# The gate groups beside the long convolutions as split products, paced by chunk

**Trace summary.** One profiled execution on the slowest core, in us unless ns is written; L12 is line 12 of the kernel. 1 busy time (PEld: TensorE's weight loads), 2 busy tenths in 40 slices (PEclk: granted clock), 3 DMA queues, 4 the chain that ended last, 5 costly groups with the idle time before them and its releaser, 6 DMA issues.

```text
span 4430.6 us, 70104 instructions
## 1 busy us (share of the span) xinstructions
PE 4114.4 (93%) x27936; PEld 3631.5 (82%) x27936; DVE 2739.0 (62%) x5225; ACT 1719.1 (39%) x3208; POOL 137.0 (3%) x148
## 2 busy tenths in 40 slices
PE   8988788999999999998979988889999998999998
PEld 7534368999999888898978888888656998999998
DVE  5667765765665565638656777775434757655654
ACT  4243344544444422225433343432001445444443
POOL 0000000000000000000011111220000000000000
PEclk9989889999999999989999999999889999999999
DMA  6732234656666587846732222224324645656553
GB/s 187 237 114 74 72 95 146 192 187 187 186 189 207 153 263 253 264 126 204 220 96 68 63 67 57 63 59 121 101 74 124 221 153 162 190 186 186 186 186 124
DMA packets 383157, 669.44 MB, mean 151 GB/s; under 512 B 43986, under 2 KB 77523, under 8 KB 382317
## 3 DMA queue, kind: packets, MB, share of 16 engines
q1 hardware_dynamic: 329280, 597.83, 44.1%
q10 hardware_dynamic: 53548, 67.12, 4.6%
HBM read 634.82 MB, written 29.41 MB: 150 GB/s over the span
## 4 chain that ended last, share of the span: by engine, by line
PE 52%; DVE 9%; issue 2%; ACT 2%; ACTq 1%; POOL 0%; DMA 0%; DVEq 0%; POOLq 0%
PE acc L600 9%; PE acc L602 9%; PE acc L601 9%; PE acc L642 7%; PE bank L1940 2%; PE bank L1931 2%; PE bank L600 2%; PE bank L601 2%; PE bank L602 2%; PE bank L1938 1%; PE bank L2429 1%; PE acc L1736 1%; ACT weights_hi L560 1%; DVE weights_lo L575 1%; DVE arena L1770 1%
## 5 line engine op out<-in xcount | busy, mean ns | idle before, releaser
L575 DVE TENSOR_TENSOR weights_lo<-weights_ring,weights_hi 128x512 fp32r<-128x512 f32 x1664 | 1132.0, 691 | 917.1 <-ACT weights_hi L560 914.7
L560 ACT ACTIVATE weights_hi<-weights_ring 128x512 fp32r<-128x512 f32 x1664 | 1029.6, 628 | 1171.3 <-PE acc L602 942.5
L601 PE MATMUL acc<-arena_halves,weights_hi 128*128 128x256 f32 (+2 forms) x3584 | 1044.5, 291 | 0.0
L600 PE MATMUL acc<-arena_halves,weights_lo 128*128 128x256 f32 (+1 forms) x3392 | 992.3, 293 | 28.4 <-DVE weights_lo L575 19.5
L602 PE MATMUL acc<-arena_halves,weights_hi 128*128 128x256 f32 (+1 forms) x3392 | 988.2, 291 | 0.0
L600 PE MATMUL acc<-moving_halves,weights_lo 128*128 128x256 f32 (+1 forms) x2816 | 793.4, 282 | 53.4 <-DVE weights_lo L575 52.3
L602 PE MATMUL acc<-moving_halves,weights_hi 128*128 128x256 f32 (+1 forms) x2816 | 787.0, 279 | 0.0
L601 PE MATMUL acc<-moving_halves,weights_hi 128*128 128x256 f32 x2624 | 731.8, 279 | 0.0
L601 PEld LDWEIGHTS acc<-arena_halves,weights_hi 128*128 128x128 f32 x3584 | 676.7, 189 | 15.2 <-issue 0.5
L600 PEld LDWEIGHTS acc<-arena_halves,weights_lo 128*128 128x128 f32 x3392 | 644.2, 190 | 47.0 <-DVE weights_lo L575 19.0
L602 PEld LDWEIGHTS acc<-arena_halves,weights_hi 128*128 128x128 f32 x3392 | 644.3, 190 | 14.7
(11 more groups left out here) (475 smaller groups left out, 4910.2 us busy)
## 6 DMA issues: line engine op xcount, KB each, us to landing
weights_ring<-in_w_in SPq DMA_DIRECT2D x624, 256.0 KB, 3.0
weights_ring<-in_w_ff SPq DMA_DIRECT2D x512, 256.0 KB, 3.0
weights_ring<-in_w_ada SPq DMA_DIRECT2D x384, 256.0 KB, 3.1
weights_ring<-in_w_up SPq DMA_DIRECT2D x256, 256.0 KB, 3.0
weights_ring<-in_w_down SPq DMA_DIRECT2D x256, 256.0 KB, 3.3
weights_ring<-in_w_out SPq DMA_DIRECT2D x128, 256.0 KB, 3.2
weights_ring<-in_w_branch SPq DMA_DIRECT2D x96, 256.0 KB, 3.4
s_state<-arena ACTq DMA_DIRECT2D x36, 256.0 KB, 2.6
```

Of the source, the lines that this page charges most:

```text
L560: a.activation(whi, k.slot(g.ring[kc]), ACT.Copy).then_inc(*s.made("scalar_done", "high", n))
L575: v.tensor_tensor(wlo, k.slot(g.ring[kc]), whi.bitcast(F32), ALU.subtract).then_inc(*s.made("vector_done", "low", n))
L600: pe.matmul(g.out[m], wlo[:, cols], xhi, start=first, stop=False, skip_group_check=g.shared)
L601: pe.matmul(g.out[m], whi[:, cols], xlo, start=False, stop=False, skip_group_check=g.shared)
```

**Starting point.**

| | before |
|---|---|
| time, median of 3 runs (lowest to highest) | 4436.04 us (4430.94 to 4437.92) |
| span of the profiled execution | 4430.6 us |
| busy: PE, PEld | 4114.4 us (93%), 3631.5 us (82%) |
| busy: DVE, ACT, POOL | 2739.0 us (62%), 1719.1 us (39%), 137.0 us (3%) |
| mean granted TensorE clock | 0.958 |
| HBM over the span | 150 GB/s |

**Computes.**

```python
def _fft_long_conv(u, h_fwd, h_bwd, skip):
    L = u.shape[1]
    kfull = jnp.concatenate([h_fwd, jnp.zeros_like(h_fwd[:1]), h_bwd[:0:-1]], axis=0)
    uf = jnp.fft.rfft(u.astype(jnp.float32), n=2 * L, axis=1)
    kf = jnp.fft.rfft(kfull.astype(jnp.float32), n=2 * L, axis=0)
    y = jnp.fft.irfft(uf * kf[None], n=2 * L, axis=1)[:, :L]
    return (y + u.astype(jnp.float32) * skip).astype(u.dtype)

def _hyena(hh, conv_w, conv_b, filt_params, skip, is_grid):
    L = hh.shape[1]
    filt = _hyena_filters(L, *filt_params)
    z = _short_conv(hh, conv_w, is_grid) + conv_b
    v, *gates = jnp.split(z, HY_ORDER + 1, axis=-1)
    y = v
    for n, gate in enumerate(gates):
        y = gate * _fft_long_conv(y, filt[:, n, 0], filt[:, n, 1], skip[n])
    return y
...
    parts = _split(u @ lp["w_in"], IN_SIZES)
...
    gate = jax.nn.sigmoid(gate_in.reshape(bsz, L, N_BRANCH, D_MODEL))
    y = jnp.sum(gate * proj, axis=2) @ lp["w_out"]
```

**Change tried.** Gate groups 6 to 11 become split groups, with operand halves held in the memory of `mixed` and `level_masks` (high) and `moving` (low). All three engines go through them with the loops of the other split groups, and a `Hyena` object gives out the steps of the convolution before chunks, by a list of places (in chunks); TensorE's steps come four chunks earlier than those of the other two. The plain copies out of PSUM (after the transpositions and after the transforms) move from VectorE to ScalarE, the second skip row and taps are loaded as soon as the spectrum is made, and the gates are stored seven chunks into the next group instead of two.

```diff
--- before.py
+++ after.py
@@ -273,6 +273,8 @@
         with nc.sbuf_tensor("moving_halves", [P, KD, 512], F32R) as self.xin_r:
             pass
         self.xin = sb("moving", KD, 512)
+        with nc.sbuf_tensor("mixed_halves", [P, 16, T], F32R) as mix_r:
+            pass
         self.mix = sb("mixed", 16, T)
         self.rstd = sb("rstd", L)
         self.mods = sb("mods", 96, 2)
@@ -284,7 +286,10 @@
         with nc.sbuf_tensor("arena_halves", [P, ARENA], F32R) as self.arena_r:
             pass
         self.arena = sb("arena", ARENA)
+        with nc.sbuf_tensor("level_halves", [P, 14, T], F32R) as level_r:
+            pass
         self.level_own = sb("level_masks", 7, 512)
+        self.x3_hi = [mix_r[:, kc, :] if kc < 12 else level_r[:, kc - 12, :] for kc in range(KD)]
         masks = self.c("masks").rearrange("p (r l t) -> p r l t", r=2, l=7)
         self.masks = [masks[:, r] for r in range(2)]
         self.upto = [self.c("upto")[:, P * r:P * r + P] for r in range(2)]
@@ -449,8 +454,10 @@
         whole = dict(whole=lambda kc: self.xin[:, kc, 0:T])
         for n in range(11, 13):
             read(n, **whole)
-        for n in range(12):
+        for n in range(6):
             gates(n, **whole)
+        for n in range(6, 12):
+            gates(n, high=lambda kc: self.x3_hi[kc], low=lambda kc: self.xin_r[:, kc, 0:T])
         for b in range(3):
             for n in range(4):
                 add("w_branch", 4 * b + n, io["w_branch%d" % b], n, 8, T, merge_branch,
@@ -558,8 +565,8 @@
             if n >= k.HALVES:
                 a.wait_ge(*s.at("halves_used", n - k.HALVES))
             a.activation(whi, k.slot(g.ring[kc]), ACT.Copy).then_inc(*s.made("scalar_done", "high", n))
-            if i and 2 <= kc < 7:
-                evacuate_scalar(k, groups[i - 1], kc - 2)
+            if i and kc - behind(groups[i - 1]) in range(5):
+                evacuate_scalar(k, groups[i - 1], kc - behind(groups[i - 1]))
     for m in range(5):
         evacuate_scalar(k, groups[-1], m)
 
@@ -574,8 +581,8 @@
             v.wait_ge(*s.at("high", n))
             v.tensor_tensor(wlo, k.slot(g.ring[kc]), whi.bitcast(F32), ALU.subtract).then_inc(*s.made("vector_done", "low", n))
             s.mark("vector_done", "ring_free", g.ring[kc])
-            if i and 2 <= kc < 7:
-                evacuate_vector(k, groups[i - 1], kc - 2)
+            if i and kc - behind(groups[i - 1]) in range(5):
+                evacuate_vector(k, groups[i - 1], kc - behind(groups[i - 1]))
             for column, c in after.get((g.index, kc), ()) if g.name == "w_in2a" else ():
                 modulation_column(k, column, c)
     for m in range(5):
@@ -662,14 +669,17 @@
 def summed(g, m):
     return "summed", g.name, g.index, m | 1 if g.shared else m
 
+def behind(g):
+    return 7 if g.evacuate is store_gates else 2
+
 def evacuate_vector(k, g, m):
-    if g.evacuate not in (store_state, store_read):
+    if g.evacuate not in (store_state, store_read, store_gates):
         g.evacuate(k, g, m)
 
 def evacuate_scalar(k, g, m):
     if g.evacuate is squared_relu:
         square_high(k, g, m)
-    elif g.evacuate in (store_state, store_read):
+    elif g.evacuate in (store_state, store_read, store_gates):
         g.evacuate(k, g, m)
     elif g.evacuate is keep_gate:
         gate_scalar(k, g, m)
@@ -2331,15 +2341,23 @@
     for c in range(24):
         if c < 17:
             hyena_raw(k, c + 7)
-        yield
+        if c >= 2:
+            hyena_kept(k, c - 2)
+        yield
+    hyena_kept(k, 22)
+    hyena_kept(k, 23)
     for n in range(2):
         a.wait_ge(*s.at("hy_reduced", n))
         a.activation(h64, h64, ACT.Sin).then_inc(*s.made("scalar_done", "hy_sin", n))
         yield
     barrier(k, "scalar", "hy_filter")
+    hyena_row(k, 0)
     for n in range(2):
-        hyena_row(k, n)
-        for _ in range(27):
+        yield from convolve_scalar(k, n)
+        if n == 0:
+            a.wait_ge(*s.at("hy_spectrum", n))
+            hyena_row(k, 1)
+        for _ in range(4):
             yield
         barrier(k, "scalar", "hyena%d" % n)
     for _ in range(8):
@@ -2385,11 +2403,7 @@
             v.wait_ge(*s.at("hy_t", c - 8))
         conv_vector(k, k.hy_y[c % 8], k.hy_raw[c % 8], lambda j: taps[:, j, c:c + 1], 4, k.p("hy_conv_b")[:, c:c + 1])
         s.mark("vector_done", "hy_conv", c)
-        if c >= 2:
-            hyena_kept(k, c - 2)
-        yield
-    hyena_kept(k, 22)
-    hyena_kept(k, 23)
+        yield
     for n, bias in enumerate(("hy_b1", "hy_b2")):
         v.wait_ge(*s.at("hy_hidden", n))
         serial(k, v.tensor_scalar(h64, k.bank[0][0:64, 0:T], k.p(bias)[0:64, :], None, ALU.add, ALU.bypass))
@@ -2409,10 +2423,10 @@
         yield
 
 def hyena_kept(k, c):
-    v, s = k.nc.vector, k.s
-    v.wait_ge(*s.at("hy_t", c))
-    copy(k, k.hz[:, :, P * c:P * c + P], k.bank[c % 4][:, 0:T].rearrange("p (j t) -> p j t", j=2)).then_inc(
-        *s.made("vector_done", "hy_z", c))
+    a, s = k.nc.scalar, k.s
+    a.wait_ge(*s.at("hy_t", c))
+    a.activation(k.hz[:, :, P * c:P * c + P], k.bank[c % 4][:, 0:T].rearrange("p (j t) -> p j t", j=2), ACT.Copy).then_inc(
+        *s.made("scalar_done", "hy_z", c))
 
 def matrices(k):
     return [k.mats[:, i, :].rearrange("p (a b) -> p a b", a=2) for i in range(4)]
@@ -2430,15 +2444,31 @@
             mm.then_inc(*s.made("tensor_done", "hy_" + name, n, m, half))
             yield
 
-def transform_vector(k, n, name, dst, following):
-    v, s = k.nc.vector, k.s
+def transform_scalar(k, n, name, dst, following):
+    a, s = k.nc.scalar, k.s
     for m in range(2):
         for half in range(2):
-            v.wait_ge(*s.at("hy_" + name, n, m, half))
-            v.tensor_copy(half_of(dst, m, half), k.bank[2 * m + half][:, :]).then_inc(*s.made("vector_done"))
+            a.wait_ge(*s.at("hy_" + name, n, m, half))
+            a.activation(half_of(dst, m, half), k.bank[2 * m + half][:, :], ACT.Copy).then_inc(*s.made("scalar_done"))
             for f in following:
-                s.mark("vector_done", "hy_bank", n, f, 2 * m + half)
+                s.mark("scalar_done", "hy_bank", n, f, 2 * m + half)
             yield
+
+def convolve_scalar(k, n):
+    a, s = k.nc.scalar, k.s
+    for _ in range(4):
+        yield
+    yield from transform_scalar(k, n, "kr", k.kr, ["ki"])
+    yield from transform_scalar(k, n, "ki", k.ki, ["last", "ur"])
+    for half in range(2):
+        a.wait_ge(*s.at("hy_last", n, half))
+        a.activation(k.ki[0:1, 0, 512 * half:512 * half + 512], k.bank[half][0:1, :], ACT.Copy).then_inc(*s.made("scalar_done"))
+        s.marks["hy_bank", n, "ur", half] = ("scalar_done", s.value["scalar_done"])
+        yield
+    yield from transform_scalar(k, n, "ur", k.hs, ["ui"])
+    yield from transform_scalar(k, n, "ui", k.hd, [])
+    s.mark("scalar_done", "hy_transformed", n)
+    yield
 
 def convolve_tensor(k, n):
     pe, s, h64 = k.nc.tensor, k.s, k.hidden[0:64, :]
@@ -2494,17 +2524,10 @@
     v.tensor_tensor(hs[0:1, 0, :], hs[0:1, 0, :], row, ALU.add).then_inc(*s.made("vector_done", "hy_sum_difference", n))
     for b in range(4):
         s.mark("vector_done", "hy_bank", n, "kr", b)
-    yield from transform_vector(k, n, "kr", kr, ["ki"])
-    yield from transform_vector(k, n, "ki", ki, ["last", "ur"])
-    for half in range(2):
-        v.wait_ge(*s.at("hy_last", n, half))
-        v.tensor_copy(ki[0:1, 0, 512 * half:512 * half + 512], k.bank[half][0:1, :]).then_inc(*s.made("vector_done"))
-        s.marks["hy_bank", n, "ur", half] = ("vector_done", s.value["vector_done"])
+    for _ in range(18):
         yield
     ur, ui, tmp = hs, hd, k.w3
-    yield from transform_vector(k, n, "ur", ur, ["ui"])
-    yield from transform_vector(k, n, "ui", ui, [])
-    v.wait_ge(*s.now("vector_done"))
+    v.wait_ge(*s.at("hy_transformed", n))
     serial(k, v.tensor_tensor(tmp, ui, ki, ALU.mult))
     serial(k, v.tensor_copy(row, tmp[0:1, 0, :]))
     serial(k, v.memset(tmp[0:1, 0, :], 0.0))
@@ -2522,16 +2545,54 @@
             v.tensor_tensor(half_of(z, m, half), k.bank[2 * m + half][:, :], gate, ALU.mult).then_inc(*s.made("vector_done"))
             yield
 
-def hyena_shares():
-
-    convolution = [1, 1, 1, 9] + [1.6] * 18 + [19] + [0] * 4
-    shares = [16] + [2] * 24 + [6, 11] + 2 * convolution + [1] * 8
-    shares[53] = 6
-    return shares
-
-def hyena2(k, me, hyena, whole):
-    beside(hyena(k), hyena_shares(), [(whole(k, g), 36) for g in k.some("gates", *range(6, 12))])
-    barrier(k, me, "hyena")
+def hyena_steps():
+
+    convolution = [0.6, 0.6, 0.6, 8] + [0.4] * 18 + [13] + [0] * 4
+    shares = [10] + [1.5] * 24 + [5, 8] + 2 * convolution
+    at = [90 * sum(shares[:i + 1]) / sum(shares) for i in range(len(shares))]
+    return at + [6 * KD - 4 + c / 2 for c in range(8)]
+
+class Hyena:
+
+    def __init__(self, strand, ahead=0):
+        self.strand, self.at, self.given, self.ahead = strand, hyena_steps(), 0, ahead
+
```

(42 more changed lines are left out.)

**Predicted.** Around the long convolutions TensorE was taken to set the time. Savings of 42 us against 57 us of costs gave +15, less some 5 us of old waits: 4446 us, range 4410 to 4475.

**After the run.** Change in run time: +0.30%.

The change made the kernel a little slower: 4447.22 us (median; 4427.50 to 4465.68) against 4434.65 us (4427.07 to 4444.00), a ratio of 1.0030 with a 95% interval of 1.0019 to 1.0041, some 13 us. The span of the profiled execution is 4457.4 us, 10 us over its median, and 10 of its 27 us over the one before had come about ahead of the stage that was changed, in code that is the same; so the two traces are compared within the stage.

What follows compares the result with a forecast made beforehand.

Steps and rivals of the forecast that it cites:

- A split chunk costs 1.34 us instead of 1.73 us, so 96 chunks save 37 us: TensorE's gate groups: twelve records a split chunk against eight a whole one, 96 x 0.39 = 37 us off.
- The earlier load of the second skip row saves its 5 us wait: Long convolutions: loading the second skip row earlier takes off the 5 us wait for it.
- At the spectrum product VectorE works 16.5 us without a break, TensorE has four chunks, and stands for 11 us, twice: Two long convolutions: TensorE has about 5.4 us of chunks during VectorE's spectrum product, then stands about 11 us each: +22.
- The window products leave 4 us more, twice: Long convolutions: two window products, 4.6 us on VectorE, leave TensorE some 4 us more standing in each: +8.
- The short convolutions become VectorE's, +17 us: Short convolutions: VectorE needs 2.2 us a channel against 1.5 us of TensorE, 24 x 0.7 = +17.
- the start and the filter, +5 us: The start and the filter's chain were put at +5 us.
- Moving the copies to ScalarE takes no: Copies out of PSUM: moving them to ScalarE takes no time off TensorE.
- The clock, +5 us: TensorE after standstills: as much half clock (0.50) as before or more, +5 us.
- Some 5 us of old waits go: Old waits: some 5 us of them come off the sum of +15 us.
- The rivals: Experiments' other explanations for the loss: ScalarE (copies, high halves, issues), the pacing, or the clock; no chance given.

**Why the prediction was right, and where its terms were off.**

The prediction was 4446 us, 10 us more than before, and 4447 us were measured, 13 us more. The main cause is the one it named: the low halves of the weights for the split gate groups are made on VectorE, in program order with the convolution's own work. So TensorE waits for low halves behind each long run of that work, and it waits for that work behind the low halves. With the low halves left out for five of the six groups, and everything else of the change kept, the kernel took 4387.27 us on a chip on which the kernel before took 4423.48 us: by the ratios to the kernel before (0.9925 against 1.0030) 46 us less than with them.

The ledger by the runs: the copies on ScalarE and the early row, with the gate groups whole, took 19 us off; splitting the groups without waiting for low halves a further 14 us (ratios 0.9957 and 0.9925, a difference that its intervals barely tell from none); waiting for the low halves put 46 us on. That is +13 us. The steps hang together: what the first took off is in part lost again in the third, as the early row shows below.

- *A split chunk costs 1.34 us instead of 1.73 us, so 96 chunks save 37 us.* The price was right, the saving was not. Between the kernel with whole groups and early row and the one without low halves TensorE's busy time in the stage fell by 35 us (298.6 to 263.4), but the stage by only 22 us (321.0 to 299.3), and the measured times by 14 us. A product that is cheaper on TensorE also comes sooner to the waits that had lain under it: 7.4 us for the spectrum, where it was 1 us. The Trainium skill, "FP8 and Floating Point Precision", section "TensorE Precision Notes", says that a true fp32 product takes four passes through the array. The trace agrees: one column block of a whole chunk takes 0.43 us (1.73 / 4) and one fp32r matmul of a split chunk 0.11 us (1.34 / 12), 3.9 times less.
- *The earlier load of the second skip row saves its 5 us wait.* In the changed kernel it did not. TensorE waited 7.6 us for skip rows before (1.8 and 5.8) and 5.6 us after: the wait of the second convolution went, and that of the first grew, for a cause that stays open. With the gate groups left whole, the early row and the copies on ScalarE saved 19 us together; there the tap products behind the row, the convolution's first, took 18.9 us with their chunks instead of 30.5 us, because 24 us at half clock had gone as well. In the changed kernel the second convolution's tap products were back at half clock for some 16 us.
- *At the spectrum product VectorE works 16.5 us without a break, TensorE has four chunks, and stands for 11 us, twice.* The trace shows 12.2 us, twice. With four of the six large passes left out the standstill fell to about 3 us, TensorE's idle time in the stage by 20 us, and the time by 29 us, give or take 8 (expected 18).
- *The window products leave 4 us more, twice.* The trace shows 5.9 us, twice, and the size was luck: by the forecast's own reckoning four chunks, 5.4 us, would have covered 4.6 us of VectorE. TensorE does not run out of low halves there, it waits for the products, which VectorE reaches only behind the low halves ahead of them. With the low halves left out beside the long convolutions alone, all four standstills went and the time fell by 35 us. The four together are 36 us, but 7.4 us of wait for the spectrum came in their place, and in the traces 12 us of the gain are busy time at a lower clock.
- *The short convolutions become VectorE's, +17 us; the start and the filter, +5 us.* By the traces TensorE's idle time up to the first tap product rose by 17.5 us (11.9 to 29.4), of which 4 are the first skip row: 14 us for both terms, where 22 were put. With the low halves left out in the short convolutions and the filter alone the idle time there fell to 17.1 us and the kernel's time by 13 us, give or take 8.
- *Moving the copies to ScalarE takes nothing off TensorE.* With the copies put back on VectorE in the changed kernel the ratio was 1.0036, against 1.0030.
- *The clock, +5 us.* It was not tried by itself. By the traces TensorE's busy time fell by 31 us (309.9 to 279.0), where 37 us were saved by price; the 6 us between them go with the lower clock (0.90 and 0.89 in the two long convolutions before, 0.87 and 0.84 after).
- *Some 5 us of old waits go.* The traces do not show it, but for the 2 us of the skip rows.

In the prediction's own terms the two traces read: TensorE's busy time -31 us, where -37 + 5 were forecast, and its idle time +50 us (26.7 to 76.3), where +42 were (52 of new waits, less 5 for the row and 5 of old waits). The mechanism was right, and each term was within some 8 us of its measure. That the total came out within 1 us is luck: the stage grew by 19 us in these traces and the time by 13 us, the difference of the times has itself an interval of 5 us to either side, and the short convolutions, put too dear, stand against standstills put too cheap and waits that did not go.

The rivals: had ScalarE alone or the pacing alone held the time, leaving the low halves out would have changed nothing, since ScalarE's work stayed at 102 us in the stage and the pacing was the same; had the copies on ScalarE been at fault, the kernel with whole groups and those copies would have been slower, and it was 19 us faster. The clock is no rival but a part of the cost: with the low halves left out the stage lost 40 us of idle time and 16 us of busy time for the same products. Another pacing of the convolution's steps among the chunks was not tried.

**What to carry to other kernels.**

When a product is changed so that it needs an operand from another engine, look up the longest unbroken run of other work in that engine's program and set it against the buffered chunks: here 16.5 us against four chunks of 1.34 us left 12.2 us of standstill. Then look the other way, at what stands behind the operands in that program: here the window products came late by 5.9 us, on an engine that was busy for half of the stage. A product that needs only its weights is dearer on TensorE, and yet can fill such gaps: here the groups left whole, with the copies and the early row, gave 0.9957 of the time before, and the split ones 1.0030. And compare TensorE's busy time for the same products between two runs, not only its idle time: here it differed by 16 us, by the clock.

**What the hardware showed.**

What idle time costs in clock cannot be read off its length. In the kernel before, after 5.8 us of idle time, the clock stayed at 1.2 GHz (0.50) for some 24 us, although the records show TensorE busy all the while with tap products and whole chunks. In the changed kernel the tap products of the second convolution followed 0.8 us of idle time, and TensorE, busy throughout, was at half clock from about 3298 to 3314 us. Without low halves the same products, after the same 0.8 us, ran at 2.4 GHz (1.00). A window of each, in that order:

```profile
3300.00:3304.00 4.00, 4.00 (x13) 2.73 (x12) 2.50 (x5) 0.63 (x1) 0.00 (x0) 0.50 0.10 10
3260.00:3270.00 10.00, 9.65 (x60) 7.03 (x59) 9.54 (x12) 3.07 (x6) 0.00 (x0) 1.00 0.27 60
```

In the standstill of 12.2 us of the changed kernel the clock fell to 0.50, and within some 4 us of dense split products it was back. The Trainium skill, "TensorE: Matmul & The Clock Gate", section "What's actually happening", has it that "the default state is throttled, and activity releases the throttle". The falls in the standstills of 5.8 and 12.2 us and the fast return agree; the 24 and 16 us at half clock with busy records stand beside it unexplained.
